# Layer 0's adaLN vectors on TensorE in one-column f32 products, with its weight tiles, the small matrices and one x block loaded at other moments

## The chip, the cores and the metric

The kernel runs on the 8 NeuronCores of one Trainium2 chip. Each core computes one of the 8 batch elements, and the cores don't exchange anything. The metric is the device time of one execution, in microseconds (us), of the slowest core.

## The reference, cut to what matters

```python
cs = jax.nn.silu(c)                                   # c: one vector of 1024 per batch element
for l in range(2):                                    # D_MODEL 1024, SEQ 2048
    mod = (cs @ ada_w[l] + ada_b[l])[:, None, :]      # ada_w[l]: 1024 x 6144, f32
    sh1, sc1, g1, sh2, sc2, g2 = jnp.split(mod, 6, axis=-1)
    h = rmsnorm(x, norm1_g[l]) * (1.0 + sc1) + sh1
    p = h @ w_in[l]                                   # 1024 x 3456
    y = concat(rglru(p), hgrn2(p), rwkv7(p)) * mix_beta[l]
    x = x + g1 * (y @ w_out[l])
    h = rmsnorm(x, norm2_g[l]) * (1.0 + sc2) + sh2
    x = x + g2 * swiglu(h, ffn_w_gate[l], ffn_w_up[l], ffn_w_down[l])
return rmsnorm(x, final_g)
```

The change touches `cs @ ada_w[0]` only: a vector of 1024 times a matrix of 1024 x 6144. The first sixth pair of its result (sh1, sc1) is needed before the first projection of the first token block, g1 before the first block is added to x, and the rest before the first feed-forward block.

## The kernel before, in words

The 2048 tokens are cut into 8 blocks of 256, for each of two layers: 16 steps `s`. In a step, threads run side by side: `norm` (the norm of the next block), `ab` and `ci` (the input projections, 27 weight chunks of 128 columns), `a2`, `b2`, `cp` (RG-LRU, HGRN2 and the preparation of RWKV-7), `scan` and `out` (RWKV-7's chunked scan and the output projection of the block before), and from step 3 on the feed-forward threads. Each engine's program is the same weave of these threads: the tables `START_0`, `START_1`, `START_2`, `STEP_ORDER` and so on say in which order the threads take their ticks, on every engine alike. An engine works strictly through its program, so whatever stands behind a waiting instruction waits too. A thread `ada` holds the adaLN groups of layer 0 in steps 1 and 2.

The matrix of layer 0's adaLN comes in 48 tiles of 128 x 1024 f32 (512 KB), each with 128 of the 6144 outputs. Group `j` is the work on tile `j`. Before the change VectorE does it: `ada_group` multiplies the tile, outputs on the partitions, by the row `CB` (silu(c), the same on all partitions) and sums along the row into a column of `MODR[0]`. Groups 0 to 15 stand ahead of step 0, 24 in step 1 and 8 in step 2. The tiles pass through a ring of five buffers `AW`, so tile `n` is loaded when group `n - 5` is done: tiles 0 to 20 are issued by SP ahead of everything else, tiles 21 to 47 by ScalarE in the ticks of `ada`. `CB`, `AW` and the x blocks `XB` lie in one tensor, which the profile calls `FFN`: a row "FFN<-FFN 128x1024" is a group's product, "FFN<-ada_w" a tile's load, "FFN<-xT" the load of an x block by `load_xo`.

The 27 chunks of w_in are first used in step 0: GpSimd loads each with a cast from f32 to bf16 ("wbf<-wts", line 2090) into a ring of 14 buffers `WBF`, and the first 14 wait besides for the landing of tile `4 + n`. SP stores each such chunk in bf16 (`store_first`), and buffer `n % 14` is free again once its chunk is used and stored. The small matrices `RGBD`, `IGBD`, `WAUP` (`small(0)`) and `GUP` follow SP's 21 tiles. In steps 1, 2 and 3 GpSimd casts the other weights in DRAM (line 2097), each released by a mark in the scan's products. `XN`, `NST` and `HBF` are the norm's input, its scaled rows and the projections' operand; line 111 is TensorE's helper, 94 VectorE's `scalar_tensor_tensor`, 83 ScalarE's `activation`.

Of the kernel before, what the change touches and what calls it, by code (L numbers as in the profile page):

```python
# [11 lines left out]
L = 2  # L12
D = 1024
# [181 lines left out]
def blockdiag(w):  # L195
# [14 lines left out]
START_0 = (  # L210
    "ci*5 ab ci*2 ab*3 ci*3 ab ci*7 norm*2 ab b2 cp ab b2*2 cp*2 ab b2*2 cp ab*3 cp ab a2*2 ab a2 b2*2 ab b2*3 a2 "
    "b2*2 norm b2*3 cp b2 a2 b2 norm a2 b2*3 norm b2 a2 b2*3 norm*4 b2*2 norm b2*2 a2 norm a2*2 ")
START_1 = (
# [4 lines left out]
    "norm out b2*2 a2 norm ada b2 a2 norm*2 b2 norm b2 norm out b2 out norm out ada b2 norm b2 ada out*3 b2 out "  # L218
    "b2 norm a2*2 out ada out b2 a2 b2*2 ")
START_2 = (  # L220
# [5 lines left out]
STEP_ORDER = (  # L226
# [72 lines left out]

def weave(s, running):  # L300
    for n in merged(s):
# [80 lines left out]
def emit(nc, at, known):  # L382
# [73 lines left out]
    XB = cut(FFN, HM * TF // 2, 3 * 8 * TB, "p (b f t) -> p b f t", b=3, f=8)  # L456
    CB = FFN[:, 0:D]
    AW = [FFN[:, D * (i + 1):D * (i + 2)] for i in range(NAB)]
# [91 lines left out]

    ld_cols, ld_cst, ld_crow = sig("ld_cols", 16), sig("ld_cst", 16), sig("ld_crow", 16)
    ld_small, ld_gup = sig("ld_small", 16), sig("ld_gup", 16)
# [8 lines left out]
    consts, idbf, lay_act, lay_dve = sig("consts"), sig("idbf"), sig("layer_consts_act"), sig("layer_consts_dve")  # L561
    ada_act, ada_dve, state0 = sig("ada_act"), sig("ada_dve"), sig("state_zeroed")
    ld_fac, ld_x14, st_last = sig("ld_fac", 16), sig("ld_x14", 16), sig("st_last", 16)
# [467 lines left out]
    def pe_run(pe, s):  # L1031
        make = {"ab": pe_ab, "ci": pe_ci, "scan": pe_scan, "gu": pe_gu, "dh": pe_dh, "a2": pe_a2, "b2": pe_b2,
                "cp": pe_cp, "out": pe_out, "norm": pe_norm, "gs": pe_gs, "ds": pe_ds}
        weave(s, {n: make[n](pe, *a) if n in make else iter(range(ticks_of(n, a))) for n, a in plan(s).items()})

    def tensor_program(eng):
        pe = HeldPe(eng)
        pe.wait_ge(*consts.of("pool"))
        for _ in pe_norm(pe, 0):
            pass  # L1040
        for s in range(NS + 2):
            pe_run(pe, s)
        pe.flush()
# [3 lines left out]
    def act_start(act):  # L1047
        act.wait_ge(*ld_crow.of())
        act.activation(CB, CB, AF.Silu).then_inc(*ada_act.up("c"))
        act.wait_ge(*lay_dve.of("lbdiff"))  # L1050
        act.activation(DER[1][:, 2:5], DER[1][:, 2:5], AF.Sigmoid).then_inc(*lay_act.up("lb"))
        for l in range(L):
            act.activation(DER[l][:, 0:2], col(f"lam{l}", 0, 2), AF.Exp, scale=-1.0).then_inc(*lay_act.up("e", l))
        for l in range(L):
            if l == 0:
                act.wait_ge(*consts.of("pool"))
            act.wait_ge(*lay_act.of("e", l))
            act.activation(DER[l][:, 0:2], DER[l][:, 0:2], AF.Ln, bias=one_c).then_inc(*lay_act.up("softplus", l))
# [423 lines left out]
    def act_run(act, s):  # L1482
        make = {"ab": act_ab, "ci": act_ci, "scan": act_scan, "gu": act_gu, "dh": act_dh, "a2": act_a2, "b2": act_b2,
                "cp": act_cp, "out": act_out, "norm": act_norm, "h2": act_h2, "ada": act_ada, "ad": act_ad, "gs": act_gs, "ds": act_ds}
        weave(s, {n: make[n](act, *a) if n in make else iter(range(ticks_of(n, a))) for n, a in plan(s).items()})

    def scalar_program(eng):
# [3 lines left out]
        for _ in act_norm(act, 0):  # L1491
            pass
        load_xo(act, 0)
        for s in range(NS + 2):
# [5 lines left out]
    def dve_start(dve):  # L1500
# [19 lines left out]
        dve.wait_ge(*ada_act.of("c"))  # L1520
        norm = dve_norm(dve, 0)
        for j in range(16):
            ada_group(dve, j)
            if j in (3, 6, 9, 12):
                next(norm)
        for _ in norm:
            pass

    def ada_group(dve, j):
        dve.wait_ge(*ada_sig(j).of(j))  # L1530
        w = AW[j % NAB]
        dve.scalar_tensor_tensor(w, w, 1.0, CB, ALU.mult, ALU.mult, accum_out=MODR[0][:, j:j + 1]).then_inc(*ada_dve.up("g", j))
        if j in ADA_PARTS:
            dve.wait_ge(*ada_dve.of("g", j))
            ada_ready(dve, 0, j, 0)

    def ada_half(dve, j, d):
# [4 lines left out]
        if d and j in ADA_PARTS:  # L1542
# [67 lines left out]
    def dve_ab(dve, s):  # L1610
# [468 lines left out]
    def gpsimd_program(pool):  # L2079
# [20 lines left out]
    def sync_program(sp):  # L2100
# [19 lines left out]
        def x_traffic(s, i):  # L2120
# [12 lines left out]
            if i in (41, 42) and q < NQ - 1:  # L2133
# [7 lines left out]
                sp.dma_start(out=xf_part(q, k), in_=xpart(mid_d[q // (NQ // L)], q, k)).then_inc(*ld_xf.up(q, k))  # L2141
        sp.dma_start(out=CB, in_=crow_d).then_inc(*ld_crow.up())
# [126 lines left out]
```

## Time and profile before

| | us |
|---|---|
| median of 3 runs (lowest, highest) | 2342.55 (2340.5, 2349.19) |
| the profiled execution, device time | 2348.41 |
| span of its slowest core, core 5 | 2346.8 |
| spans of its eight cores | 2313.1 to 2346.8 |
| TensorE, VectorE, ScalarE busy in that span | 2064.0, 1642.4, 1276.7 |
| TensorE's granted clock over the span, core 5 | 0.954 |

The page of the profile describes core 5, the slowest. "Busy" is the time in which an engine has an instruction in work. The granted clock is a share of 2.4 GHz, so that 0.5 is the lower level, 1.2 GHz. The device time of an execution is 1.6 us more than the longest span. In the trace one f32 product of TensorE has two records of MATMUL and two of LDWEIGHTS (the engine "PEld").

### The profile page before, as it was taken

The numbers are of one execution on the slowest core, as the hardware profiler recorded it, in microseconds if no ns is written. First come the engines' busy times: TensorE is split into PE (matmuls) and PEld (weight loads), VectorE is DVE, ScalarE is ACT, GpSimd is POOL, SyncE is SP. The second block draws the span as 40 slices with busy tenths as digits, with TensorE's granted clock in tenths as the row PEclk, the third lists the DMA queues.
The fourth block names the chain that finished last, engine by engine and source line by source line (L and its number), as shares of the span: only waits on it lengthen the run. The fifth ranks groups of instructions, "written<-read, shape, count | busy, mean of one in ns | idle before, by whom it ended". The sixth has DMA issues, their size and how long they took to land.

```text
span 2346.8 us, 60381 instructions; the slowest of 8 cores (2313.1 to 2346.8 us)
## 1 busy us (share of the span) xinstructions
PE 2064.0 (88%) x23994; PEld 1320.9 (56%) x23994; DVE 1642.4 (70%) x3467; ACT 1276.7 (54%) x2698; POOL 100.8 (4%) x213
## 2 busy tenths in 40 slices
PE   0567575999999999999989999999999999999987
PEld 0455354656465555656555655656565655656666
DVE  4376868677796968677785958677786959675353
ACT  2454445565664746566655747565665647463231
POOL 1101011000000000000000000000000000000000
PEclk9777787999999999999999999999999999999999
DMA  9965999989789796969788786968447644645677
GB/s 246 241 180 135 264 182 166 217 195 241 217 209 284 196 249 196 248 180 259 213 219 244 175 226 147 251 175 253 119 153 220 199 145 130 202 160 162 203 222 258
DMA packets 213496, 480.09 MB, mean 205 GB/s; under 512 B 25840, under 2 KB 27632, under 8 KB 205296
## 3 DMA queue, kind: packets, MB, share of 16 engines
q1 hardware_dynamic: 198656, 407.00, 58.7%
q0 software_dynamic: 10384, 52.97, 15.2%
q10 hardware_dynamic: 4176, 16.25, 2.3%
q8 instruction: 192, 3.15, 0.6%
q14 instruction: 88, 0.72, 0.1%
HBM read 494.73 MB, written 78.12 MB: 244 GB/s over the span
## 4 chain that ended last, share of the span: by engine, by line
PE 54%; DVE 15%; ACT 14%; DMA 13%; issue 2%; SPq 2%; ACTq 0%; DVEq 0%; POOLq 0%
PE PS L111 54%; DMA wbf<-wbf 8%; ACT L83 4%; DVE FFN L94 3%; ACT E L83 2%; ACT RX L83 2%; DMA FFN<-xT 2%; DVE NST L94 1%; DVE RX L91 1%; ACT SG L83 1%; DMA FFN<-ada_w 1%; DVE NSQ L91 1%; SPq L2184 1%; ACT SQ L83 1%; DVE wbf L94 1%
## 5 line engine op out<-in xcount | busy, mean ns | idle before, releaser
L111 PE MATMUL PS<-H,wbf 128*128 128x512 bf16 (+1 forms) x3168 | 682.2, 360 | 51.2 <-ACT SG L83 33.7
L111 PE MATMUL PS<-HBF,wbf 128*128 128x256 bf16 x3456 | 430.4, 281 | 44.5 <-DMA wbf<-wbf 18.4
L111 PEld LDWEIGHTS PS<-H,wbf 128*128 128x128 bf16 x3168 | 283.6, 98 | 303.5 <-issue 58.7
L111 PEld LDWEIGHTS PS<-HBF,wbf 128*128 128x128 bf16 x3456 | 333.2, 100 | 112.7 <-issue 29.9
L111 PE MATMUL PS<-FFN,wbf 128*128 128x512 bf16 x1232 | 287.3, 379 | 0.0
L111 PEld LDWEIGHTS PS<-RX 64*64 64x64 bf16 x6144 | 127.5, 111 | 121.7 <-issue 66.6
L103 DVE CAST RX<-PS 128x384 bf16<-128x384 f32 (+1 forms) x160 | 82.7, 517 | 155.0 <-PE PS L111 155.0
L86 ACT CAST RX<-PS 128x384 bf16<-128x384 f32 (+1 forms) x160 | 71.5, 447 | 219.2 <-PE PS L111 219.2
L111 PE MATMUL PS<-RX 64*64 64x64 bf16 (+1 forms) x6144 | 161.7, 195 | 33.0 <-DVE RX L91 22.5
L111 PEld LDWEIGHTS PS<-FFN,wbf 128*128 128x128 bf16 x1232 | 117.0, 98 | 122.6 <-DVE FFN L94 1.4
L94 DVE SCALAR_TENSOR_TENSOR FFN<-PS,MOD,FFN 128x256 f32<-128x256 f32 (+1 forms) x248 | 140.0, 596 | 37.5 <-PE PS L111 33.2
L83 ACT ACT_TABLE_LOAD x120 | 154.0, 1283 | 14.3 <-PE PS L111 10.9
L2097 POOL DMA_DIRECT2D wbf<-wts x167 | 81.5, 488 | 1450.7 <-PE PS L111 1266.5
L91 DVE TENSOR_TENSOR RX<-RX,PS 128x384 bf16<-128x384 bf16 x160 | 81.8, 550 | 82.8 <-PE PS L111 82.6
L91 DVE TENSOR_TENSOR FFN<-SG,PS 128x512 bf16<-128x512 f32 x154 | 105.1, 683 | 24.7 <-PE PS L111 13.4
L83 ACT ACTIVATE SG<-PS 128x512 f32<-128x512 f32 x154 | 92.4, 600 | 55.0 <-PE PS L111 54.5
L91 DVE TENSOR_TENSOR RX<-PS,CST 128x384 bf16<-128x384 f32 x160 | 81.4, 549 | 47.3 <-PE PS L111 47.2
L111 PE MATMUL PS<-YAB,wbf 128*128 128x256 bf16 x640 | 96.6, 284 | 7.8 <-DVE FFN L94 7.0
L94 DVE SCALAR_TENSOR_TENSOR P<-PS,OMU,RY 128x256 f32<-128x256 f32 x160 | 70.8, 475 | 19.6 <-ACT RY L83 19.5
L91 DVE TENSOR_TENSOR NSQ<-NSQ 128x512 f32<-128x512 f32 (+1 forms) x128 | 79.0, 617 | 3.4 <-ACT NSQ L83 2.5
L83 ACT ACTIVATE HBF<-NST,MOD 128x256 bf16<-128x256 f32 x128 | 55.6, 496 | 40.4 <-DVE NST L94 40.4
L111 PEld LDWEIGHTS PS<-YAB,wbf 128*128 128x128 bf16 x640 | 61.9, 101 | 25.5 <-issue 10.4
(226 smaller groups left out, 3536.2 us busy)
## 6 DMA issues: line engine op xcount, KB each, us to landing
wbf<-wbf SPq DMA_DIRECT2D x1154, 256.0 KB, 6.8
wbf<-wts POOLq DMA_DIRECT2D x202, 256.0 KB, 8.6
wbf<-ada_w SPq DMA_DIRECT2D x96, 256.0 KB, 7.2
FFN<-ada_w ACTq DMA_DIRECT2D x27, 512.0 KB, 8.1
FFN<-ada_w SPq DMA_DIRECT2D x21, 512.0 KB, 13.0
xmid<-FFN SPq DMA_DIRECT2D x8, 1024.0 KB, 8.5
xend<-FFN SPq DMA_DIRECT2D x16, 512.0 KB, 13.0
XN<-xend SPq DMA_DIRECT2D x8, 1024.0 KB, 10.9
```

Of the source, the lines that this page charges most:

```text
L83: return self.on(self.eng.activation(*a, **k))
L86: return self.on(self.eng.copy(*a, **k))
L91: return self.on(self.eng.tensor_tensor(*a, **k))
L94: return self.on(self.eng.scalar_tensor_tensor(*a, **k))
L103: return self.on(self.eng.tensor_copy(*a, **k))
L111: return self.on(self.eng.matmul(*a, **k))
L2097: pool.dma_start(out=wbf_d[cl, cc], in_=wts_d[cl, cc]).then_inc(*cast1[k % NCAST].up(k))
L2184: sp.dma_start(out=WBF[n % NWB][:], in_=wbf_d[STREAM[n][1], STREAM[n][2]]).then_inc(*ld_w[n % NWB].up(n))
```

## The change

`cs @ ada_w[0]` goes to TensorE. The host lays the tiles of layer 0 out the other way round, inputs on the partitions, so that tile `j` is eight blocks of 128 x 128; a new input `ccol` holds c as 8 columns, and `CC` is its silu. A group is now eight f32 products, each with a block as the stationary operand and one column of `CC` as the moving one, summed in column `j` of PSUM bank 7. VectorE keeps only `ada_part`, the small additions when a part is complete. Ahead of step 0 TensorE has 16 groups, the norm's product behind the tenth; in steps 1 and 2 a tick of `ada` on TensorE is a group.

SP loads 16 tiles ahead, with the small matrices behind the twelfth; tiles 16 to 20 are issued by ScalarE at the 46th tick of step 0's weave, and the x block 0 (`load_xo(act, 0)`) at the 71st, no longer ahead of step 0. The 512 KB row of c isn't loaded at the start. The first three tables of the weave are new, and VectorE's conv thread waits in steps 1 to 3 for the step before's `y`.

```diff
+    def ada_group(pe, j):
+        pe.wait_ge(*ada_sig(j).of(j))
+        for k in range(8):
+            last = pe.matmul(pb(7)[:, j:j + 1], AW[j % NAB][:, k * 128:k * 128 + 128], CC[:, k:k + 1], start=k == 0, stop=k == 7)
+        last.then_inc(*ada_pe.up("g", j))
+
+    def pe_ada(pe, s):
+        n = 16 + sum(k for at_, k in ADA_GROUPS.items() if at_ < s)
+        for i in range(ADA_GROUPS[s]):
+            ada_group(pe, n + i)
+            yield
...
         pe.wait_ge(*consts.of("pool"))
-        for _ in pe_norm(pe, 0):
-            pass
+        pe.wait_ge(*ada_act.of("c"))
+        for j in range(16):
+            ada_group(pe, j)
+            if j == 9:
+                for _ in pe_norm(pe, 0):
+                    pass
...
-        act.wait_ge(*ld_crow.of())
-        act.activation(CB, CB, AF.Silu).then_inc(*ada_act.up("c"))
+        act.wait_ge(*ld_ccol.of())
+        act.activation(CC[:], CC[:], AF.Silu).then_inc(*ada_act.up("c"))
...
+        def early(i):
+            if i == EARLY_ADA:
+                for n in range(16, 16 + NAB):
+                    load_ada(act, n)
+            if i == EARLY_X:
+                load_xo(act, 0)
...
-    def ada_group(dve, j):
-        dve.wait_ge(*ada_sig(j).of(j))
-        w = AW[j % NAB]
-        dve.scalar_tensor_tensor(w, w, 1.0, CB, ALU.mult, ALU.mult, accum_out=MODR[0][:, j:j + 1]).then_inc(*ada_dve.up("g", j))
+    def ada_part(dve, j):
         if j in ADA_PARTS:
-            dve.wait_ge(*ada_dve.of("g", j))
-            ada_ready(dve, 0, j, 0)
+            dve.wait_ge(*ada_pe.of("g", j))
+            ada_ready(dve, 0, j, pb(7))
...
+        if 1 <= s <= 3:
+            dve.wait_ge(*a_dve.of("y", s - 1))
         dve.wait_ge(*a_act.of("xa", s))
...
     def load_ada(eng, n):
         if n >= NAB:
-            eng.wait_ge(*ada_dve.of("g", n - NAB))
+            eng.wait_ge(*ada_pe.of("g", n - NAB))
...
                 if n < NWB:
-                    pool.wait_ge(*ld_ada[(4 + n) % NAB].of(4 + n))
+                    pool.wait_ge(*ada_sig(min(4 + n, 15)).of(min(4 + n, 15)))
...
-        for n in range(16 + NAB):
-            load_ada(sp, n)
...
-        small(0)
+        for n in range(16):
+            load_ada(sp, n)
+            if n == 11:
+                small(0)
```

The head of TensorE's program, ahead of step 0 and into its projections (CC,FFN are the new products, HBF,wbf the projections, P,WAUP the small matrices'):

```order
-L111 MATMUL PS<-NSQ,ONES 128x256
-L111 MATMUL PS<-HBF,wbf 128x256 x80
-L111 MATMUL PS<-P,WAUP 128x256 x4
-L111 MATMUL PS<-HBF,wbf 128x256 x32
-L111 MATMUL PS<-P,WAUP 128x256 x2
-L111 MATMUL PS<-HBF,wbf 128x256 x40
+L111 MATMUL PS<-CC,FFN 128x1 x80
+L111 MATMUL PS<-NSQ,ONES 128x256
+L111 MATMUL PS<-CC,FFN 128x1 x48
+L111 MATMUL PS<-HBF,wbf 128x256 x96
+L111 MATMUL PS<-P,WAUP 128x256 x6
+L111 MATMUL PS<-HBF,wbf 128x256 x56
```

Sixteen groups of eight products now stand ahead of the first projection, and two more chunks (16 products) ahead of the products with WAUP. The second place is TensorE's program at the beginning of step 1, between the projections and the scan's small products (64x64 and 64x128), as it stands after the change:

```order
+L111 MATMUL PS<-CC,FFN 128x1 x8
+L111 MATMUL PS<-BH,AR 64x64 x24
+L111 MATMUL PS<-CC,FFN 128x1 x8
+L111 MATMUL PS<-HBF,wbf 128x256 x32
+L111 MATMUL PS<-CC,FFN 128x1 x8
+L111 MATMUL PS<-HBF,wbf 128x256 x16
+L111 MATMUL PS<-AR,KH 64x128 x24
```

Before the change TensorE had none of these groups; three of step 1's 24 stand in this stretch, between products of the scan and of the projections. The third place is the head of SP's queue after the change (before, it is crow instead of CC, 21 tiles in one row, then the three small matrices and GUP):

```order
L2166 DMA CC<-ccol 128x8
L2167 DMA COLS<-cols 128x254
L2168 DMA CST<-cst 128x320
L2169 DMA P<-ident 128x64
L2077 DMA FFN<-ada_w 128x1024 x12
L2171 DMA RGBD<-rgbd 128x2x128
L2172 DMA IGBD<-igbd 128x2x128
L2173 DMA WAUP<-wa_up 128x384
L2077 DMA FFN<-ada_w 128x1024 x4
L2178 DMA GUP<-g_up 128x384
L2138 DMA wbf<-wbf 128x1024 x8
L2085 DMA XN<-xT 128x2048
```

The stores of the first eight chunks (wbf<-wbf) now stand behind 16 tiles, where 21 stood ahead of them.

## Rows read from the trace of the kernel before

**Rows 1.** The page's head and its second part: 40 slices of the span.
```profile
span 2346.8 us, 60381 instructions; the slowest of 8 cores (2313.1 to 2346.8 us)
PE   0567575999999999999989999999999999999987
PEclk9777787999999999999999999999999999999999
DMA  9965999989789796969788786968447644645677
```
**Rows 2.** Busy time by stage: engine, busy us (xinstructions), granted clock, DMA share, GB/s.
```profile
0.00:57.40 57.40, 1.22 (x2) 0.52 (x3) 27.22 (x62) 12.32 (x23) 7.61 (x24) 1.00 0.97 246
57.40:101.60 44.20, 27.94 (x164) 18.99 (x164) 9.08 (x22) 11.80 (x34) 6.33 (x12) 0.77 1.05 245
153.10:272.00 118.90, 77.50 (x1126) 57.68 (x1126) 94.21 (x194) 53.73 (x125) 7.99 (x16) 0.80 0.78 199
272.00:412.00 140.00, 95.00 (x1252) 70.50 (x1252) 99.72 (x209) 72.53 (x163) 16.57 (x34) 0.77 0.97 183
412.00:550.00 138.00, 131.36 (x1570) 83.18 (x1571) 99.36 (x206) 83.39 (x177) 12.16 (x25) 1.00 0.94 212
```
**Rows 3.** VectorE's groups by form, of 0:57.4, of 153.1:272 and of 272:412.
```profile
L94 DVE SCALAR_TENSOR_TENSOR FFN<-FFN 128x1024 f32<-128x1024 f32 x16 | 19.4, 1224 | 15.9 <-DMA FFN<-ada_w 15.7
...
L94 DVE SCALAR_TENSOR_TENSOR FFN<-FFN 128x1024 f32<-128x1024 f32 x21 | 25.2, 1217 | 0.0
...
L94 DVE SCALAR_TENSOR_TENSOR FFN<-FFN 128x1024 f32<-128x1024 f32 x11 | 13.2, 1217 | 0.0
```
**Rows 4.** The chain of waits in 153:275 (shares), and its two longest pieces in 272:412.
```profile
by line: PE PS L111 34.1%; DVE FFN L94 11.7%; DVE RX L91 10.3%; issue 4.7%; DVE NSQ L91 2.5%; ACT SQ L83 2.4%; DVE RX L103 2.2%; DVE P L94 2.0%; ACT HBF L83 1.7%; DVE YAB L94 1.7%; DVE RY L94 1.5%; DVE YC L91 1.4%; DVE RX L100 1.4%; ACTq L7
...
305.13 34.45 DMA wbf<-wbf
363.97 35.76 DMA FFN<-xT
```
**Rows 5.** Timeline to 101.6: ScalarE's silu, groups 4 and 15, the first projection.
```profile
10.24 1.06 ACT L83 ACTIVATE FFN<-FFN 128x1024 f32<-128x1024 f32 x1 [7.45 <-DMA FFN<-crow]
...
21.50 1.22 DVE L94 SCALAR_TENSOR_TENSOR FFN<-FFN 128x1024 f32<-128x1024 f32 x1 [1.48 <-DMA FFN<-ada_w]
...
51.77 1.22 DVE L94 SCALAR_TENSOR_TENSOR FFN<-FFN 128x1024 f32<-128x1024 f32 x1 [1.75 <-DMA FFN<-ada_w]
...
57.41 7.56 PE L111 MATMUL PS<-HBF,wbf 128*128 128x256 bf16 x48 [12.11 <-ACT HBF L83]
```
**Rows 6.** LDWEIGHTS of f32 blocks: timeline, then durations min/median/max.
```profile
44.08 0.50 PEld L111 LDWEIGHTS PS<-NSQ,ONES 128*128 128x128 f32 x2 [44.08 <-DVE NSQ L91]
...
113.94 0.30 PEld L111 LDWEIGHTS PS<-U,RGBD 128*128 128x128 f32 x2 [2.27 <-issue]
...
L111 PEld LDWEIGHTS PS<-RY,CST x6: 288/337/337, 106.9 to 108.8; 128*128 128x128 f32 x6
...
L111 PEld LDWEIGHTS PS<-U,RGBD x4: 186/190/190, 113.9 to 114.5; 128*128 128x128 f32 x4
```
**Rows 7.** Three short stretches: busy by engine, then the granted clock.
```profile
106.90:109.10 2.20, 2.19 (x5) 1.83 (x6) 0.00 (x0) 2.16 (x3) 0.00 (x0) 0.50 1.09 203
113.90:114.80 0.90, 0.82 (x4) 0.78 (x5) 0.90 (x3) 0.90 (x3) 0.00 (x0) 1.00 1.04 262
129.60:150.00 20.40, 10.08 (x201) 8.34 (x202) 17.82 (x42) 10.45 (x26) 0.00 (x0) 0.50 0.24 70
```
**Rows 8.** TensorE at 131.28: the matmuls of twelve small products, and their loads.
```profile
131.28 0.51 PE L111 MATMUL PS<-RX 64*64 64x32 bf16 x12 [3.96 <-DVE RX L91]
...
131.28 0.40 PEld L111 LDWEIGHTS PS<-RX 64*64 64x64 bf16 x12 [4.24 <-DVE RX L91]
```
**Rows 9.** GpSimd's and TensorE's waits in step 0.
```profile
77.74 0.53 POOL L2090 DMA_DIRECT2D wbf<-wts  x1 [18.47 <-DMA wbf<-wbf]
...
75.51 2.08 PE L111 MATMUL PS<-P,WAUP 64*128 64x256 f32 x8 [6.73 <-DMA WAUP<-wa_up]
100.57 1.05 PE L111 MATMUL PS<-HBF,wbf 128*128 128x256 bf16 x8 [1.39 <-DMA wbf<-wts]
```
**Rows 10.** GpSimd's wait for the scan's marks in 272:412: total, times, longest.
```profile
POOL wbf L2097 <- PE PS L111: 161.6, 30, 70.7
```

More of the change, by code:

```diff
@@ L210 @@
 START_0 = (
-    "ci*5 ab ci*2 ab*3 ci*3 ab ci*7 norm*2 ab b2 cp ab b2*2 cp*2 ab b2*2 cp ab*3 cp ab a2*2 ab a2 b2*2 ab b2*3 a2 "
-    "b2*2 norm b2*3 cp b2 a2 b2 norm a2 b2*3 norm b2 a2 b2*3 norm*4 b2*2 norm b2*2 a2 norm a2*2 ")
+    "ab ci*6 ab ci*4 ab ci*2 ab ci ab ci*3 norm*2 ci ab cp ab b2*3 cp b2*2 ab cp ab cp ab*2 cp a2 ab a2 ab b2*2 "
+    "ab b2*2 a2 b2 a2 b2 cp b2*2 a2 b2 norm b2 a2 b2*3 norm a2 b2 norm b2 norm*2 b2*2 norm b2*2 norm*2 b2*3 a2 "
+    "norm a2*2 b2 ")
 START_1 = (
[4 rows of a table removed]
-    "norm out b2*2 a2 norm ada b2 a2 norm*2 b2 norm b2 norm out b2 out norm out ada b2 norm b2 ada out*3 b2 out "
-    "b2 norm a2*2 out ada out b2 a2 b2*2 ")
-START_2 = (
[5 rows of a table removed]
[6 rows of a table added]
+START_2 = (
[5 rows of a table added]
 STEP_ORDER = (
@@ L244 @@
     "fs h2 fs*2 h2*3 gs h2*5 gs fin fs gs*2 fin*4 gs*2 fs gs fin gs*2 fs gs*10 fin gs*4 fin gs*22 ds*2 fs*2 ds*24 ")
+EARLY_ADA, EARLY_X = 45, 70
 ADA_GROUPS = {1: 24, 2: 8}
@@ L297, in merged, with weave @@
     return names
-def weave(s, running):
-    for n in merged(s):
+def weave(s, running, before=None):
+    for i, n in enumerate(merged(s)):
+        if before:
+            before(i)
         assert next(running[n], "end") != "end", n
@@ L388, in emit @@
     crow_d = din("crow", [128, D])
+    ccol_d = din("ccol", [128, 8])
     ident_d = din("ident", [128, 64])
@@ L441, in emit @@
     EPS = tile("EPS", [128, 6])
+    CC = tile("CC", [128, 8])
     IDB = tile("IDB", [128, 64], BF16)
@@ L456, in emit @@
     XB = cut(FFN, HM * TF // 2, 3 * 8 * TB, "p (b f t) -> p b f t", b=3, f=8)
-    CB = FFN[:, 0:D]
     AW = [FFN[:, D * (i + 1):D * (i + 2)] for i in range(NAB)]
@@ L549, in by256 @@
         return ap.rearrange("p (a b) -> p a b", b=TB)
-    ld_cols, ld_cst, ld_crow = sig("ld_cols", 16), sig("ld_cst", 16), sig("ld_crow", 16)
+    ld_cols, ld_cst, ld_ccol = sig("ld_cols", 16), sig("ld_cst", 16), sig("ld_ccol", 16)
     ld_small, ld_gup = sig("ld_small", 16), sig("ld_gup", 16)
@@ L561, in emit @@
     consts, idbf, lay_act, lay_dve = sig("consts"), sig("idbf"), sig("layer_consts_act"), sig("layer_consts_dve")
-    ada_act, ada_dve, state0 = sig("ada_act"), sig("ada_dve"), sig("state_zeroed")
+    ada_act, ada_pe, ada_dve, state0 = sig("ada_act"), sig("ada_pe"), sig("ada_dve"), sig("state_zeroed")
     ld_fac, ld_x14, st_last = sig("ld_fac", 16), sig("ld_x14", 16), sig("st_last", 16)
@@ L1032, in pe_run @@
         make = {"ab": pe_ab, "ci": pe_ci, "scan": pe_scan, "gu": pe_gu, "dh": pe_dh, "a2": pe_a2, "b2": pe_b2,
-                "cp": pe_cp, "out": pe_out, "norm": pe_norm, "gs": pe_gs, "ds": pe_ds}
+                "cp": pe_cp, "out": pe_out, "norm": pe_norm, "ada": pe_ada, "gs": pe_gs, "ds": pe_ds}
         weave(s, {n: make[n](pe, *a) if n in make else iter(range(ticks_of(n, a))) for n, a in plan(s).items()})
+    def ada_group(pe, j):
[8 more added lines that the diff above has]
+            yield
     def tensor_program(eng):
@@ L1484, in act_run @@
                 "cp": act_cp, "out": act_out, "norm": act_norm, "h2": act_h2, "ada": act_ada, "ad": act_ad, "gs": act_gs, "ds": act_ds}
-        weave(s, {n: make[n](act, *a) if n in make else iter(range(ticks_of(n, a))) for n, a in plan(s).items()})
+        def early(i):
[4 more added lines that the diff above has]
+                load_xo(act, 0)
+        weave(s, {n: make[n](act, *a) if n in make else iter(range(ticks_of(n, a))) for n, a in plan(s).items()}, early if s == 0 else None)
     def scalar_program(eng):
@@ L1492, in scalar_program @@
             pass
-        load_xo(act, 0)
         for s in range(NS + 2):
@@ L1519, in dve_start @@
             dve.tensor_scalar(DER[l][:, 0:2], DER[l][:, 0:2], -4.0, None, ALU.mult).then_inc(*lay_dve.up("nsp4", l))
-        dve.wait_ge(*ada_act.of("c"))
         norm = dve_norm(dve, 0)
[L1522 to L1525, printed above, removed]
+        for _ in range(4):
+            next(norm)
+        ada_part(dve, 15)
         for _ in norm:
             pass
-    def ada_group(dve, j):
-        dve.wait_ge(*ada_sig(j).of(j))
-        w = AW[j % NAB]
-        dve.scalar_tensor_tensor(w, w, 1.0, CB, ALU.mult, ALU.mult, accum_out=MODR[0][:, j:j + 1]).then_inc(*ada_dve.up("g", j))
+    def ada_part(dve, j):
         if j in ADA_PARTS:
-            dve.wait_ge(*ada_dve.of("g", j))
-            ada_ready(dve, 0, j, 0)
+            dve.wait_ge(*ada_pe.of("g", j))
+            ada_ready(dve, 0, j, pb(7))
     def ada_half(dve, j, d):
@@ L1546, in ada_half, with ada_ready @@
             dve.wait_ge(*ada_dve.of("sum", j))
-            ada_ready(dve, 1, j, 1)
-    def ada_ready(dve, l, j, r):
+            ada_ready(dve, 1, j, MODR[1])
+    def ada_ready(dve, l, j, raw):
         a, b, o = ADA_PARTS[j]
-        dve.tensor_tensor(MOD[l][:, a:b], MODR[r][:, a:b], col(f"ada_b{l}", a, b - a), ALU.add).then_inc(*ada_dve.up("mod", l, a))
+        dve.tensor_tensor(MOD[l][:, a:b], raw[:, a:b], col(f"ada_b{l}", a, b - a), ALU.add).then_inc(*ada_dve.up("mod", l, a))
         if o is not None:
@@ L1559, in dve_ada @@
         for i in range(ADA_GROUPS[s]):
-            ada_group(dve, n + i)
+            ada_part(dve, n + i)
             yield
@@ L2047, in ada_sig @@
     def ada_sig(n):
-        return (ld_ada if n < 16 + NAB else ld_ada_later)[n % NAB]
+        return (ld_ada if n < 16 else ld_ada_later)[n % NAB]
     def load_ada(eng, n):
         if n >= NAB:
-            eng.wait_ge(*ada_dve.of("g", n - NAB))
+            eng.wait_ge(*ada_pe.of("g", n - NAB))
         eng.dma_start(out=AW[n % NAB], in_=ada_d[0, n]).then_inc(*ada_sig(n).up(n))
@@ L2141, in x_traffic @@
                 sp.dma_start(out=xf_part(q, k), in_=xpart(mid_d[q // (NQ // L)], q, k)).then_inc(*ld_xf.up(q, k))
-        sp.dma_start(out=CB, in_=crow_d).then_inc(*ld_crow.up())
+        sp.dma_start(out=CC[:], in_=ccol_d).then_inc(*ld_ccol.up())
         sp.dma_start(out=COLS[:], in_=cols_d).then_inc(*ld_cols.up())
@@ L2242, in make_in_maps @@
     f = lambda a: np.ascontiguousarray(np.asarray(a, np.float32))
-    ada = np.asarray(inp["ada_w"], np.float32).transpose(0, 2, 1).reshape(L, 48, 128, D)
+    ada = np.asarray(inp["ada_w"], np.float32).transpose(0, 2, 1).reshape(L, 48, 128, D).copy()
+    ada[0] = np.asarray(inp["ada_w"], np.float32)[0].reshape(8, 128, 48, 128).transpose(2, 1, 0, 3).reshape(48, 128, D)
     shared = {
@@ L2256, in make_in_maps @@
         m["crow"] = np.ascontiguousarray(np.broadcast_to(c[b], (128, D)))
+        m["ccol"] = np.ascontiguousarray(c[b].reshape(8, 128).T)
         maps.append(m)
```

20 rows, old and new, of tables (START_1, START_2) are left out of this document.

## The prediction

> **What bounds the kernel now.** I read the slices first, to see where a change of the first 400 us can count: from slice 8 on TensorE is 90% busy at a granted clock near full, and only the first seven slices (7 x 58.7 = 411 us) show it at 0 to 7 tenths, with the DMA queues nearly full [rows 1]. Then I split these by stage [rows 2]. Up to 57.4 us TensorE does almost nothing (1.22 us) and the DMA share is 0.97: the start is bound by what is loaded. In step 0's projections (57.4 to 101.6) the share is 1.05. In step 1 (153.1 to 272) it drops to 0.78, and VectorE is the fullest engine, 94.2 of 118.9 us, against 77.5 for TensorE, which is idle for 41.4 us. In step 2 (272 to 412) the queues are full again, 0.97, and TensorE is idle for 45.0 of 140 us. From step 3 on TensorE is the bound, 131.4 of 138 us.
>
> The chain of waits says the same: in step 1 34.1% is TensorE's and 11.7% VectorE's line 94 on FFN, nearly all of it groups of the adaLN; in step 2 two waits on loads, 34.45 and 35.76 us, are half of the stage [rows 4].
>
> **What the change removes.** VectorE loses 16 groups ahead of step 0, 21 in the stage of step 1 and 11 in that of step 2, 19.4, 25.2 and 13.2 us [rows 3]. At the start VectorE was waiting for tiles anyway (15.7 us of waits on the loads [rows 3]), so nothing is won there by itself. The loads ahead of step 0's weights lose five tiles, the row of c and an x block, 2.6 + 0.5 + 1.0 = 4.2 MB, at 246 GB/s [rows 2] 17 us of queue time; these bytes, but for the row, move to the end of step 0 and have to fit there.
>
> **What a group costs on TensorE.** No row shows a product of one column. It has two records of LDWEIGHTS of 128 columns like every f32 product, and almost nothing to stream, so I take the pace of the loads. At the granted clock of 0.50 [rows 7] a first load takes 0.288 us and two take 0.50 [rows 6], so the second ends 0.21 behind the first. At 1.00 [rows 7] it is 0.186 and 0.30, so 0.11 [rows 6]. The pair at 44.08 takes 0.50 as well, so TensorE was at its lower level then, whatever the 1.00 of that stretch says. A group is 16 loads: 3.4 us at 1.2 GHz, 1.8 us at 2.4 GHz. Below is no more than that: the loads can't be had faster than at the high level. Above is load and matmul in series: 0.34 [rows 6] + about 0.2 = 0.54 us for each load, 8.6 us a group; against that speak twelve small products, loads and matmuls, that take 0.51 us together [rows 8].
>
> Which level? In 129.6 to 150 TensorE was busy for half of the time, but with small products alone, and the clock stayed at 0.50 [rows 7]. A run of one-column products moves still less data. So I take the low level for the whole start, 3.4 us, and about 3.3 in steps 1 and 2, where the clock was 0.80 and 0.77 on the mean [rows 2] and groups will pull it down.
>
> The Trainium skill, "TensorE: Matmul & The Clock Gate", section on LDWEIGHTS, gives a load as the number of columns divided by 1.2 ns, so 107 ns, without a difference by the clock. The trace agrees with it at the high level alone. By that rule a group would be 1.7 us and the whole change worth about what the first rival gives.
>
> **The start.** Group 0 can begin when silu of the small column and the first tile are there, between 10.5 and 15 us; silu waited for its row until 10.24 [rows 5], I take 12.5. 16 x 3.4, and 1.2 for the norm's product (the only work of TensorE in the first stage [rows 2]), end at 68.1; VectorE ended group 15 at 51.77 + 1.22 = 53.0, 4.4 ahead of the first projection [rows 5]. So that one moves from 57.4 to 72.5, 15 us later. What is late next? The first 14 chunks of weights keep coming meanwhile. Before, chunk 14 was issued at 77.74 only, after 18.5 us of waiting on the store of chunk 0, and TensorE waited 6.7 us more for WAUP; the nineteenth chunk's matmul began at 100.57 [rows 9]. Now the stores are issued from 52 or so on, behind 16 tiles instead of 21, and WAUP is there. So chunk 14 goes out with the first chunk's use, at 74.5, 3 us earlier than before, and the chunks after it meet a queue without tiles and x block. The delay of 15 us is thus covered by a wait that was there already, and step 0 ends 4 us earlier (bounds: 12 earlier, when only the lesser bytes count; 8 later, when the chunks are as slow as before after 72.5).
>
> **Step 1.** TensorE's 77.5 us get 21 x 3.4 = 71 more: 149 us of work in a stage that was 118.9 long. Even with no idle time at all it grows by 30. VectorE's 94.2 fall to 69, so TensorE is the bound. Queued behind each group is the scan, whose products go back and forth with VectorE; a group that stands in such a gap covers VectorE's part and is partly free, and that is why I leave only a tenth idle: 149 / 0.9 = 166, 47 more. The other products lose some clock, VectorE's relief shortens the gaps; I take 45 (30 to 65).
>
> **Step 2.** 11 x 3.4 = 37 us for 45 idle ones. The groups stand in the first half, ahead of or inside the wait for weights of 34.45 us at 305 [rows 4]. Those that fall into it are free; some seven come before it, 24 us, of which a third to a half falls into idle time and 4 us are VectorE's relief. I take 10 (0 to 25). If the cover were gone, all 37 would count.
>
> The five late tiles and the x block are small beside an idle queue (share 0.24 in 129.6 to 150 [rows 7]): nothing. VectorE's new wait on its own y is for something done a few instructions before: nothing.
>
> **Sum:** -4 + 45 + 10 = +51 us. The profiled execution was 2348.4 us for a span of 2346.8; it goes to 2399. It lies 6 us above the median of 2342.55, which so goes to 2394. Its own bounds: -12 + 30 + 0 = +18 and 8 + 65 + 25 = +98, 2360 to 2440.
>
> **Rivals.**
> - *VectorE's relief wins, faster.* Place: step 1. If a group costs 1.8 us even there, 21 are 37 us and fit into the 41.4 idle ones; the chain then loses VectorE's 11.7% of 122 us, 14 us, and the start, bound by loads again, some 14 (of the 17 above). -28: 2315. It decides below 41.4 / 21 = 2.0 us a group. For it: the high-level rows. Against it: the level that TensorE had among small products. Chance 0.13.
> - *The loads give it back, same.* Step 1 grows by 45, but step 2's waits of 34.45 and 35.76 us were queues that are then drained: -4 + 45 - 38 = +3, 2346. For it: the share of 0.78 in step 1. Against it: the casts that fill the queues in step 2 are released by the scan's marks themselves (161.6 us of waits for them [rows 10]), so they come as late as everything else. Chance 0.12.
> - *Load and matmul in series.* Start 16 x 8.6 = 138, the first projection at 156, so some +95; step 1 77.5 + 181 = 258, +139; step 2 95 + 95 = 190, +50: +284, 2627. Chance 0.05.
> - *The forecast,* a bound by the loads of weights into TensorE at the low level: 0.70.
>
> **Numbers.** 0.5% (12 us) is about what a measurement of this kernel can tell from no change. Faster 0.13 and a small part of the second rival: 0.14. Same: the rest of the second and the forecast's least part: 0.12. Slower 0.74. The range holds the forecast and the second rival, 0.82: 2336 to 2440; the likeliest case alone has 2360 to 2440.
>
> **What would show each step.** In the changed profile, 16 groups of eight products from 12 to 68 us with loads 0.21 apart and the first projection at 72 or so; no wait for WAUP, and GpSimd's fifteenth cast at 74; step 1's stage (first projection of step 1 to that of step 2) some 45 us longer with TensorE busy for 90%, and a granted clock well below 0.80; VectorE's share down. I am wrong if the groups run at 1.8 us in steps 1 and 2, or if step 1's stage is no longer than before, or if step 2's waits on loads shrink by what step 1 has lost.

## The result

The changed kernel takes 2392.86 us (median of 4 runs), beside 2345.87 for the kernel before in the same runs: 1.0177 times, 95% interval 1.0148 to 1.0207, so by the ratio 41.5 us more. Forecast were 51 more, 2394 us with 2336 to 2440. Executions in which one die ran at a lower clock than the other are left out of every ratio and comparison; without the one among the four the median is 2390.92 us, 45 more than before.

The page's head and slices of the changed kernel, beside [rows 1]:

```profile
span 2387.9 us, 61825 instructions; the slowest of 8 cores (2350.9 to 2387.9 us)
PE   8779797799999899999999989999999999999987
PEclk9977677899999999999999999999999999999999
DMA  9974779998979798987979695978556554555578
```

TensorE is now busy from the first slice on, the DMA queues have more room in slices 4 to 6, and the later slices look as before. The busy times of stages follow, with the columns as in [rows 2]. The two long ones are steps 1 and 2:

```profile
0.00:71.40 71.40, 55.65 (x259) 55.42 (x260) 8.13 (x31) 11.47 (x23) 8.14 (x25) 1.00 0.95 226
143.70:309.10 165.40, 142.89 (x1550) 120.96 (x1550) 77.31 (x164) 60.84 (x137) 8.18 (x16) 0.73 0.62 157
309.10:446.20 137.10, 106.61 (x1331) 86.68 (x1332) 76.43 (x163) 64.28 (x142) 16.07 (x33) 0.77 0.88 167
```

For all runs below I use one mark a step: the end of VectorE's last product NST<-XN for the next step's norm, on the slowest core. The stage of 118.9 us in [rows 2] ends inside step 1, so it can't be set beside the 165.4 us. From mark to mark the kernel before has, in steps 1 and 2:

```profile
149.70:277.60 127.90, 84.63 (x1196) 62.38 (x1194) 99.99 (x207) 59.77 (x135) 8.18 (x16) 0.79 0.77 197
277.60:410.90 133.30, 89.83 (x1208) 67.18 (x1209) 93.92 (x197) 68.55 (x153) 16.57 (x34) 0.77 0.98 182
```

In step 1 TensorE works 142.9 of 165.4 us where it had 84.6 of 127.9, so its idle time falls from 43.3 to 22.5 us. VectorE falls from 100.0 to 77.3 though the step is longer.

The distances of the marks, by the timelines:

| kernel | adaLN applied (end of step 0's norm) | step 0 ends | step 1 | step 2 | step 3 |
|---|---|---|---|---|---|
| before | 56.7 | 149.7 | 127.9 | 133.3 | 128.4 |
| changed | 70.7 | 144.3 | 165.6 | 137.9 | 131.8 |
| e1_loads | 59.6 | 138.5 | 127.9 | 128.5 | 133.6 |
| e2_start_pe | 70.6 | 145.4 | 140.4 | 123.6 | 135.5 |
| e3_weave | 56.2 | 143.4 | 141.2 | 120.4 | 135.9 |
| e4_bf16 | 55.4 | 128.8 | 125.5 | 125.4 | 133.2 |
| e5_one | 71.2 | 143.1 | 129.2 | 121.1 | 135.0 |
| e6_wide | 62.1 | 134.5 | 143.0 | 128.0 | 136.8 |
| e7_double | 70.0 | 143.3 | 236.5 | 171.9 | 130.9 |
| e8_old_weave | 71.5 | 147.4 | 160.3 | 143.4 | 130.5 |
| e10_bf16_old | 56.7 | 137.4 | 121.2 | 141.4 | 125.7 |

So the 41.1 us between the two spans are -5.4 in the start and step 0, +37.7 in step 1, +4.6 in step 2, +3.4 in step 3 and +0.8 in all the rest. Each row is one core of one execution. The medians over the eight cores say the same of steps 0 and 1 (-4.9 and +38.5) and somewhat more of steps 2 and 3 (+7.0 and +4.7).

The start on TensorE, the changed kernel's timeline (start us, us, engine; it answers to [rows 5]), with the first projection at the end:

```profile
11.33 34.29 PE L111 MATMUL PS<-CC,FFN 128*128 128x1 f32 x160 [11.33 <-DMA FFN<-ada_w]
45.49 1.20 PE L111 MATMUL PS<-NSQ,ONES 128*128 128x256 f32 x2
46.48 20.48 PE L111 MATMUL PS<-CC,FFN 128*128 128x1 f32 x96
71.37 7.51 PE L111 MATMUL PS<-HBF,wbf 128*128 128x256 bf16 x48 [4.41 <-ACT HBF L83]
```

Ten groups (160 records) take 34.29 us, 3.43 each. TensorE waits for the first tile only; from there it is behind the loads. GpSimd's fifteenth cast, beside [rows 9], now waits for the first chunk's use and not for a store:

```profile
73.84 0.54 POOL L2114 DMA_DIRECT2D wbf<-wts  x1 [14.89 <-PE PS L111]
```

And the loads of the groups in the start and in step 1 (min/median/max ns), beside [rows 6]:

```profile
L111 PEld LDWEIGHTS PS<-CC,FFN x256: 287/333/337, 11.3 to 66.5; 128*128 128x128 f32 x128
...
L111 PEld LDWEIGHTS PS<-CC,FFN x368: 186/192/337, 148.0 to 307.3; 128*128 128x128 f32 x184
```

In the start every load has the durations of the low level; in step 1 the median is that of the high one. The costliest group of TensorE in step 1 (xcount, busy us, mean ns):

```profile
L111 PE MATMUL PS<-CC,FFN 128*128 128x1 f32 x368 | 56.0, 284 | 0.0
```

These 23 groups take 56.0 us, 2.43 each. That is a mean of two prices: eleven of them ran wholly at a granted clock of 1.00, in 1.8 to 2.0 us, six wholly at 0.50, in some 3.5 us, and six in part at each. One of either kind:

```profile
178.62 1.95 PE L111 MATMUL PS<-CC,FFN 128*128 128x1 f32 x16
238.88 3.57 PE L111 MATMUL PS<-CC,FFN 128*128 128x1 f32 x16
```

The chain of waits of step 1 is TensorE for three quarters, where [rows 4] had 34.1%. Here it is with its longest pieces:

```profile
by line: PE PS L111 74.1%; DVE RX L91 3.4%; issue 3.4%; ACT RT L83 1.6%; ACT SQ L83 1.1%; DVE FFN L94 1.0%; ACT RX L86 0.9%; ACT RY L83 0.9%; DVE IG L100 0.8%; DVE RX L103 0.8%; DVE NST L94 0.8%; DVE YCC L94 0.7%; DVE NSQ L91 0.7%; ACT YC L
154.35 18.44 PE PS L111 x206
178.03 17.53 PE PS L111 x196
228.06 21.62 PE PS L111 x159
```

### The profile page after: what moved, and what is told of

Same layout as the page of the kernel before. It is cut to its first block, busy times and chain, and to the rows that moved or that the text cites. A ratio compares the mean times of both kernels' runs of the same rounds, so it can differ in the third digit from the quotient of the medians.

```text
span 2387.9 us, 61825 instructions; the slowest of 8 cores (2350.9 to 2387.9 us)
## 1 busy us (share of the span) xinstructions
PE 2188.6 (92%) x24762; PEld 1453.0 (61%) x24762; DVE 1588.5 (67%) x3371; ACT 1277.1 (53%) x2699; POOL 101.1 (4%) x213
## 3 DMA queue, kind: packets, MB, share of 16 engines
q1 hardware_dynamic: 197936, 403.86, 57.4%
## 4 chain that ended last, share of the span: by engine, by line
PE 60%; DVE 14%; ACT 14%; DMA 8%; issue 2%; SPq 1%; ACTq 0%; DVEq 0%; POOLq 0%
PE PS L111 60%; DMA wbf<-wbf 6%; ACT L83 4%; DVE FFN L94 2%; ACT E L83 2%; DVE NST L94 2%; ACT RX L83 2%; DVE RX L91 1%; ACT SG L83 1%; DVE NSQ L91 1%; ACT SQ L83 1%; DVE wbf L94 1%; DVE U L94 1%; ACT EN L83 1%; SPq L2208 1%
## 5 line engine op out<-in xcount | busy, mean ns | idle before, releaser
L94 DVE SCALAR_TENSOR_TENSOR FFN<-PS,MOD,FFN 128x256 f32<-128x256 f32 (+1 forms) x248 | 140.4, 599 | 32.0 <-PE PS L111 32.0
L111 PE MATMUL PS<-CC,FFN 128*128 128x1 f32 x768 | 137.2, 312 | 11.3 <-DMA FFN<-ada_w 11.3
L111 PEld LDWEIGHTS PS<-CC,FFN 128*128 128x128 f32 x768 | 136.8, 279 | 13.7 <-DMA FFN<-ada_w 11.3
```

The source lines that it names most:

```text
L94: return self.on(self.eng.scalar_tensor_tensor(*a, **k))
L111: return self.on(self.eng.matmul(*a, **k))
```

## The experiments

### What of the change costs: e1_loads, e3_weave, e2_start_pe, e5_one

**e1_loads**, the moved loads alone.

```diff
-        load_xo(act, 0)
...
+            if i == EARLY_ADA:
+                for n in range(16, 16 + NAB):
+                    load_ada(act, n)
+            if i == EARLY_X:
+                load_xo(act, 0)
...
-        for n in range(16 + NAB):
-            load_ada(sp, n)
-        small(0)
+        for n in range(16):
+            load_ada(sp, n)
+            if n == 11:
+                small(0)
```

> The kernel before with only the moved loads: 16 tiles ahead, the small matrices behind the twelfth, tiles 16 to 20 and x block 0 in step 0. The groups stay on VectorE, with the row of c and the old weave. My theory (the loss is the price of the groups on TensorE in steps 1 and 2) expects a gain at the start, since 3.7 MB fewer stand ahead of step 0's weights and the stores come sooner: 6 to 14 us faster, step 1 and 2 unchanged. The rival (the moved loads cost something later, where tiles 16 to 20 and the x block meet other traffic) expects 5 to 20 us slower.

Measured: 0.9982 (0.9956 to 1.0007), 2329.61 beside 2333.48 us. Step 0 ends at 138.5 instead of 149.7, 11 us earlier, and step 1 is as long as before. In the total the gain is 4 us, less than the 6 I had expected at least, with an interval that reaches to 0. The moved loads cost nothing. VectorE's product for tile 12 waits 10 us for its tile, which is issued behind the small matrices. Whether they are the cause wasn't tested:

```profile
50.14 1.23 DVE L94 SCALAR_TENSOR_TENSOR FFN<-FFN 128x1024 f32<-128x1024 f32 x1 [10.12 <-DMA FFN<-ada_w]
```

**e3_weave**, the new tables alone.

```diff
 START_0 = (
-    "ci*5 ab ci*2 ab*3 ci*3 ab ci*7 norm*2 ab b2 cp ab b2*2 cp*2 ab b2*2 cp ab*3 cp ab a2*2 ab a2 b2*2 ab b2*3 a2 "
+    "ab ci*6 ab ci*4 ab ci*2 ab ci ab ci*3 norm*2 ci ab cp ab b2*3 cp b2*2 ab cp ab cp ab*2 cp a2 ab a2 ab b2*2 "
...
+        if 1 <= s <= 3:
+            dve.wait_ge(*a_dve.of("y", s - 1))
```

> The kernel before with only the three new tables of the weave (and VectorE's wait for its own y that they need). Groups on VectorE, loads as before. My theory expects little, within 8 us of before, since the tables only order the same work. The rival, that the new order of the threads costs the 40 us, expects 20 to 40 us slower, most of it in step 1.

Measured: 1.0051 (1.0020 to 1.0082), some 12 us slower: more than the 8 I allowed, less than the rival's 20. Step 0 ends 6 us earlier, step 1 is 13 us longer (141.2), step 2 13 us shorter (120.4), step 3 7.5 longer. With groups on VectorE the new tables fit step 1 badly (139.9 to 144.6 us on all eight cores); they don't hold the 40 us.

**e2_start_pe**, TensorE for the 16 groups of the start only.

```diff
+        if j >= 16:
+            t = AW[j % NAB]
+            dve.scalar_tensor_tensor(t, t, 1.0, CB, ALU.mult, ALU.mult, accum_out=MODR[0][:, j:j + 1]).then_inc(*ada_dve.up("g", j))
...
-                "cp": pe_cp, "out": pe_out, "norm": pe_norm, "ada": pe_ada, "gs": pe_gs, "ds": pe_ds}
+                "cp": pe_cp, "out": pe_out, "norm": pe_norm, "gs": pe_gs, "ds": pe_ds}
```

> The changed kernel with TensorE doing only the 16 groups ahead of step 0; the 32 groups of steps 1 and 2 are VectorE's again, with the row of c loaded late in step 0. My theory expects the start of the changed kernel (5 us ahead of before at the end of step 0) and steps 1 and 2 as long as before, so 0 to 10 us faster than before. The rival, that the start or the weave holds the loss, expects 20 to 40 us slower.

Measured: 1.0061 (1.0033 to 1.0089), some 14 us slower. This is neither what I expected nor the rival's: the start is that of the changed kernel (145.4), and steps 1 and 2 are those of e3_weave (140.4 and 123.6). I had left the tables out of my expectation; with them the two runs agree.

**e5_one**, one product instead of eight in steps 1 and 2.

```diff
+        ks = range(8) if j < 16 else range(1)
-        for k in range(8):
+        for k in ks:
...
```

> The changed kernel with one product instead of eight in each of the 32 groups of steps 1 and 2 (the other seven are left out, so that part of adaLN isn't the reference's); waits, loads and order stay. My theory takes a group as 16 loads at 0.21 us, so 28 of 32 times 3.4 us of TensorE go: step 1 falls from 166 us to some 120 (VectorE has lost 25 us of work there) and the whole comes out 10 to 25 us faster than before. A rival that puts the loss on the weave, on TensorE waiting for tiles or on the queues expects it to stay at 20 to 40 us slower.

Measured: 1.0000 (0.9975 to 1.0026). Step 1 falls from 165.6 to 129.2 us and step 2 from 137.9 to 121.1, with order, waits and loads unchanged: seven products of each group are worth 53 us there. That shows the price. But the whole isn't 10 to 25 us faster than before, as I had expected, and step 1 isn't some 120 us: with VectorE rid of its 25 us in step 1 and TensorE of seven eighths of the groups the step is still 129.2, against 127.9 before. Its stages:

```profile
143.10:271.70 128.60, 93.61 (x1250) 72.65 (x1249) 76.58 (x163) 60.14 (x135) 8.18 (x16) 0.75 0.76 199
271.70:393.60 121.90, 86.15 (x1194) 65.51 (x1194) 77.81 (x169) 66.04 (x147) 16.24 (x33) 0.78 0.99 179
```

No engine is full here, 93.6 of 128.6 us at most, so that the threads' waits for one another remain as what sets this step. Which of them do was not followed up.

### Is it TensorE's time, or the place in the order: e7_double, e8_old_weave

**e7_double**, each group of steps 1 and 2 twice.

```diff
+        ks = list(range(8)) * (1 if j < 16 else 2)
-        for k in range(8):
+        for i, k in enumerate(ks):
...
```

> The changed kernel with each of the 32 groups of steps 1 and 2 done twice (the second time starts the sum anew, so the result stays). My theory: the first 7 products above one cost 37 us in step 1, for 56 us of TensorE's time, since some idle time was there; TensorE is now busy for 86%, so the second eight are paid almost in full, 24 x 2.4 to 3.4 = 58 to 80 us in step 1 and 15 to 27 in step 2: 1.046 to 1.062 of before. The rival, that the groups cost by their places in the order and not by TensorE's time, expects 1.02 to 1.03.

Measured: 1.0626 (1.0597 to 1.0656), at the upper end of what I expected. Step 1 grows by another 70.9 us, within the 58 to 80 expected, and step 2 by 34.0, above the 15 to 27. The rival's 1.02 to 1.03 is excluded. The stage of step 1:

```profile
143.60:376.30 232.70, 220.35 (x1868) 194.64 (x1867) 74.80 (x158) 59.21 (x134) 8.18 (x16) 0.62 0.42 107
```

TensorE is busy for 220 of 233 us, and the granted clock is 0.62, against 0.73 with the groups once. So the first seven products above one cost 36.4 us in step 1 and the next eight 70.9: once most of the idle time is filled, the groups are paid in full and at a lower clock.

**e8_old_weave**, the changed kernel with the three old tables.

```diff
 START_0 = (
-    "ab ci*6 ab ci*4 ab ci*2 ab ci ab ci*3 norm*2 ci ab cp ab b2*3 cp b2*2 ab cp ab cp ab*2 cp a2 ab a2 ab b2*2 "
+    "ci*5 ab ci*2 ab*3 ci*3 ab ci*7 norm*2 ab b2 cp ab b2*2 cp*2 ab b2*2 cp ab*3 cp ab a2*2 ab a2 b2*2 ab b2*3 a2 "
...
```

> The changed kernel with the three old tables of the weave, so the groups stand on TensorE where they stood on VectorE. My theory: the price is TensorE's time, which the order can hide only in part, so 1.012 to 1.028 of before. The rival, that the new weave was made for the groups and hides a good part of them, expects 1.03 or more; the rival that the new weave itself is the loss expects 1.005 or less.

Measured: 1.0170 (1.0146 to 1.0193), the same as the changed kernel's 1.0177, as my theory had it, and neither rival's. Step 1 is 5 us shorter and step 2 5.5 us longer. The new tables neither hide the groups nor hold the loss.

### The clock: e6_wide and e9_wide_again

The moving operand is one column repeated 128 times; the first column of the output is the wanted one.

```diff
-            last = pe.matmul(pb(7)[:, j:j + 1], AW[j % NAB][:, k * 128:k * 128 + 128], CC[:, k:k + 1], start=k == 0, stop=k == 7)
+            last = pe.matmul(pb(7)[:, j:j + 128], AW[j % NAB][:, k * 128:k * 128 + 128], CC[:, k:k + 1].to_broadcast([128, 128]), start=k == 0, stop=k == 7)
```

> The changed kernel with the moving operand repeated to 128 columns: a product writes 128 columns of the bank instead of one, and its first column is the wanted one, so the sums stay as they are. Streaming takes as long as a load, so if the loads set the pace, a group costs the same at the same clock. My theory: the low level of 1.2 GHz comes from moving almost no data, so the clock now rises, a group takes 1.9 us instead of 3.4 at the start (adaLN ready when the last tile is there, first projection at 55 to 62 us instead of 71) and less in step 1 (165 to 150 us): 1.003 to 1.012 of before instead of 1.018. The rival, that f32 products as such stand at the low level, or that a column costs extra, expects 3.4 us a group still and 1.018 or more.

> The same kernel as e6_wide once more, with more rounds, since too few of its executions could be compared: its profile showed groups of 2.05 us at the higher clock, the first projection at 62.8 us and step 1 at 147 us. From the marks of its profile against those of the changed kernel (step 4 ends 35 us sooner) my theory expects 0.998 to 1.008 of before; a rival by which the clock's gain is lost again later expects 1.012 to 1.018.

A timeline of TensorE in e6_wide, the first nine groups:

```profile
12.45 15.84 PE L111 MATMUL PS<-CC,FFN 128*128 128x128 f32 x112 [12.45 <-DMA FFN<-ada_w]
29.91 2.05 PE L111 MATMUL PS<-CC,FFN 128*128 128x128 f32 x16 [1.63 <-DMA FFN<-ada_w]
32.38 2.05 PE L111 MATMUL PS<-CC,FFN 128*128 128x128 f32 x16 [0.41 <-DMA FFN<-ada_w]
```

and its stages of the start and of step 1:

```profile
12.40:60.00 47.60, 35.56 (x258) 33.94 (x258) 4.38 (x12) 5.30 (x13) 7.53 (x14) 0.93 0.96 245
135.60:282.20 146.60, 121.25 (x1587) 104.49 (x1586) 79.29 (x168) 64.37 (x143) 8.18 (x16) 0.91 0.69 188
```

With 128 times the columns a group at the start is faster, 2.05 us instead of 3.43, and TensorE waits for the tiles again. From 18.6 us on the loads there last some 190 ns, the duration of the high level, but for 49.3 to 52.7, where they last some 333. In step 1 the granted clock is 0.91 instead of 0.73. So the low level of the start belonged to the one column and not to f32 products as such. At equal clock the columns cost little: in step 1 a group at 1.00 takes 1.84 to 1.95 us with one column and 1.95 to 2.05 with 128. The loads set the pace.

The first projection began at 62.77 (expected: 55 to 62). Step 1 took 143.0 us, 23 less than in the changed kernel and less than the 150 expected, and 143.0 again in e9_wide_again. Two executions of each run can be compared with the kernel before: 2344.96 and 2350.89 us beside a median of 2336.73, and 2350.7 and 2358.56 beside 2346.9. That is 1.005 and 1.003, too few for an interval, within the 1.003 to 1.012 and the 0.998 to 1.008 expected. None of the four reaches the 1.012 of the rival by which the gain is lost again.

### The loads themselves: e4_bf16 and e10_bf16_old

**e4_bf16**, the same products on the upper halves of the f32 numbers. Adaptive shift, scale and gate of layer 0 are rounded more coarsely.

```diff
+        tile_hi = AW[j % NAB].bitcast(BF16).rearrange("p (n two) -> p n two", two=2)
-            last = pe.matmul(pb(7)[:, j:j + 1], AW[j % NAB][:, k * 128:k * 128 + 128], CC[:, k:k + 1], start=k == 0, stop=k == 7)
+            last = pe.matmul(pb(7)[:, j:j + 1], tile_hi[:, k * 128:k * 128 + 128, 1], CCB[:, k:k + 1], start=k == 0, stop=k == 7)
...
```

> The changed kernel with the same products in bf16: the upper halves of the f32 tiles, read with a stride of two, and silu(c) in bf16, so adaLN of layer 0 is rounded more coarsely. One load and one matmul record a product instead of two. My theory, that the loads are the price: 8 loads of about 0.1 us or a little more, 0.8 to 1.6 us a group; the start is bound by the tiles again (first projection at 55 to 60), steps 1 and 2 come near those of the run with one product a group (128 and 122 us): 0.990 to 1.002 of before. The rival, that waits for tiles or the order cost, expects 1.01 to 1.02.

Measured: 0.9890 (0.9871 to 0.9909), 2310.43 beside 2340.87 us, the fastest version of this study and slightly beyond what I expected. Its TensorE at the start:

```profile
12.26 0.38 PE L111 MATMUL PS<-CCB,FFN 128*128 128x1 bf16 x8 [12.26 <-DMA FFN<-ada_w]
13.58 0.38 PE L111 MATMUL PS<-CCB,FFN 128*128 128x1 bf16 x8 [0.94 <-DMA FFN<-ada_w]
```

A group of eight takes 0.38 us, a ninth of 3.43, so TensorE follows the tiles and adaLN is applied at 55.4 instead of 70.7. Step 0 ends at 128.8, 21 us before the kernel before; e1_loads has 11 of these from the loads and e3_weave 6 from the tables. Step 1 is 125.5 and step 2 125.4. Beside the changed kernel only the type of the products differs, and the marks are 15.5, 40 and 12.5 us shorter in step 0, step 1 and step 2: that is what the f32 products cost beside those in bf16.

**e10_bf16_old**, the same with the old tables.

> e4_bf16 (products in bf16, 0.38 us a group) with the three old tables of the weave. Open is what VectorE's relief is worth: with the new tables, moving the groups from VectorE to nearly free products on TensorE took step 1 from 141 to 126 to 129 us, but the kernel before has 126.5 with its groups on VectorE. If the relief of 25 us is worth as much in the old weave, step 1 falls to some 112 to 116 us and the whole to 0.980 to 0.986 of before; if the old weave had hidden the groups on VectorE, step 1 stays at 124 to 128 us and the whole at 0.987 to 0.993.

Measured: 0.9914 (0.9882 to 0.9945), in the total as if the old weave had hidden the groups. Step 0 ends at 137.4, as in e1_loads, which has the same tables. Step 1 is 121.2, between the two cases: VectorE's relief of 25 us is worth 7 us in the old order, and 12 to 16 in the new one (e3_weave's 141.2 against 129.2 of e5_one and 125.5 of e4_bf16). On this core step 2, with 141.4, takes it back; on the other seven it has 128.8 to 134.5, as before the change, so that the 7 us remain there.

## Why the prediction was right, and what was off, step by step

**The price of a group at the start** held as it stood: 16 loads at 0.21 us at the low level, 3.4 us; 3.43 measured. The way there was two rows of f32 products with 256 columns, of which only the loads' spacing was used. The upper bound, load and matmul in series at 8.6 us, is excluded. That TensorE would be at its low level with one column was inferred from a stretch of small products [rows 7]; all 256 loads of the start have its durations, and e6_wide shows that the column count made the difference.

The rule of the Trainium skill, "TensorE: Matmul & The Clock Gate", section on LDWEIGHTS, gives 107 ns a load. By that rule the 16 loads of a group take 1.7 us; with one column 1.84 to 1.95 were measured at the high level, and at the low level about twice as much.

**The start** came out as forecast, in part by luck: first projection 72.5 forecast, 71.37 measured; the fifteenth cast 74.5 and 73.84; no wait for WAUP; step 0 -4 forecast, -5.4 measured. AdaLN is 14 us later than before, and the wait for the store is gone, as forecast. But the delay isn't free: in e4_bf16, with the same loads and order, adaLN is applied 15.3 us sooner and step 0 ends 15.5 us sooner, so it is paid in full. What sets it off is larger than I wrote: the moved loads by themselves give 11 us (e1_loads), and the new table of step 0 gives 6 (e3_weave), which was no term of mine. With the old table in the changed kernel only 2.3 are left (e8_old_weave ends step 0 at 147.4).

**Step 1** had the right mechanism and a price too large. I took 21 groups at 3.4 us, 71 us, and let 25 us of TensorE's idle time absorb a part. Measured from mark to mark, 23 groups take 56.0 us at 2.43, TensorE's busy time is 58 above before, 21 us of its idle time are absorbed, and the step grows by 37.7 for the 45 forecast; 14% stay idle, where I had 10%. The mis-sized term is the price in step 1: nearly half of the groups ran at the high level, near the 1.8 us that I had named as a sign of being wrong, and only a quarter wholly at the low one. Full projections stand between the groups there; whether these are the reason was not tested. The mean granted clock fell from 0.79 to 0.73, less than the "well below" that I wrote.

The count of 21 was wrong the other way: the stage of 118.9 us ends at 272.0, while the first projection of step 2 begins at 288.5, and the step has 24 groups. So the two errors offset each other in part. By the sign as I wrote it, from the first projection of step 1 to that of step 2, the kernel before has 135.3 us and the changed one 183.0, 47.7 more; but in the new order groups of step 2 stand ahead of its first projection as well. e5_one and e7_double show that the step follows the products' time.

What the forecast had wrong beside it is VectorE: by [rows 2] and [rows 4] I held it for the fullest engine and counted on its relief; e10_bf16_old gives only 7 us for the 25 in the old order.

**Step 2**: +10 forecast, +4.6 measured, but as the sum of two things of which I had named one. The products cost 16.8 us (137.9 against 121.1), and the new tables gave some 12 back (133.3 against 121.1 and 120.4). With the old tables step 2 is 10.1 longer than before (e8_old_weave), the forecast's number. That the tables themselves move time between steps, -13 in step 2 and +3 to +7 in step 3, was no term of mine. In sum the three forecast stages have +36.9 us instead of +51, and 3.4 more come in step 3.

**The rivals.** VectorE's relief alone doesn't make the change faster: its condition, a group below 2.0 us, isn't met by the mean of 2.43; at 2.05 (e6_wide) it is about even, and at 0.38 the kernel is 1.1% faster. The second rival, that the loads of step 2 give the time back, has something in it: the chain of step 2 had 34.45 and 35.76 us of loads [rows 4] and has none now. The time didn't come back with them, since the step is longer all the same. The first line of its chain is now:

```profile
by line: PE PS L111 55.5%; DVE RX L91 7.3%; issue 4.2%; DVE NST L94 2.6%; DVE RX L103 1.6%; ACT E L83 1.5%; DVE P L94 1.5%; ACT RX L86 1.3%; DVE RY L94 1.3%; DVE NSQ L91 1.2%; DVE FFN L94 1.1%; ACT SQ L83 1.1%; DVE IG L100 1.0%; ACT XS L86 
```

Either the longer step 1 or the new order is enough to remove these waits. With the old order and a long step 1 (e8_old_weave) the chain of step 2 has none; with the old order and a short one it has 32.49 us on an x block (e1_loads) and 44.71 us on weights (e10_bf16_old); with the new order it has neither of the two, though step 1 is as short as before in e4_bf16 and e5_one (there it has 13.15 and 10.60 us on an adaLN tile) and 13 us longer in e3_weave.

What stays open: why e1_loads gains 11 us by the end of step 0 and only 4 in the total (its trace is of the fastest of its ten executions, so the marks may flatter it), and what sets step 1 when no engine is full.

## What to carry to other kernels

A matrix-vector product on TensorE costs its weight loads. Read their spacing from any f32 product of the trace, at the clock level of that place (here 0.21 us at the low and 0.11 at the high one), count two a product, and compare with TensorE's idle time in the stage where they will stand, not with the time of the engine that is relieved. Relieving an engine that is 79% busy was worth a quarter of the time taken off it in one order of the work and about half or more in another. If f32 isn't needed in the matrix, the loads of bf16 are almost free.

## What the runs showed of the hardware

- An f32 block of 128 x 128 as stationary operand costs two loads of 0.21 us at the low level (3.43 us for 16) and of 0.11 at the high one (1.84 to 1.95 us for 16). Eight bf16 blocks, read with a stride of two, take 0.38 us together, at the same place in the program as the 3.43. That is nine times less, more than the factor of two in the number of loads. At a granted clock of 1.00, in step 1 of e4_bf16, they take 0.35 us.
- At the start 128 columns instead of one make a group of f32 products faster, 2.05 against 3.43 us, since the clock is then at the high level; at that level they cost 0.1 us a group more than one column.
- The page shows a granted clock of 1.00 for the first 71 us of the changed kernel, while all 256 loads there have 287 to 337 ns, the durations of 0.50. In e6_wide the loads change to the high level's durations at 18.6 us, and the page has 1.00 before and after it. A stretch ahead of the first change of the clock has to be read by the durations.
